# First token group in the feed-forward's PSUM banks, last tiles of a piece written straight into its stage, and 8 of 31 convolution taps of two groups on TensorE

### What does this kernel compute?

```python
def mixer_block(h, hist_b, hist_c, spatial_fn, w_in, a_ln_g, a_ln_b, ws_tril, a_bias,
                b_conv_w, b_conv_b, b_ln_g, b_ln_b, c_conv_w, w_out):
    z = h @ w_in
    za_u, za_v, zb_a, zb_g, zc_b, zc_c, zc_x = jnp.split(z, list(s), axis=-1)
    v = layernorm(jax.nn.gelu(za_v), a_ln_g, a_ln_b)
    ya = jax.nn.gelu(za_u) * spatial_fn(v, ws_tril, a_bias)      # 8 heads, 128 x 128
    glu = zb_a * jax.nn.sigmoid(zb_g)
    xb = jnp.concatenate([hist_b, glu], axis=1)
    yb = causal_dwconv(xb, b_conv_w) + b_conv_b                  # 31 taps, 256 channels
    yb = jax.nn.silu(layernorm(yb, b_ln_g, b_ln_b))
    xc = jnp.concatenate([hist_c, zc_c * zc_x], axis=1)
    yc = zc_b * causal_dwconv(xc, c_conv_w)                      # 3 taps
    y = jnp.concatenate([ya, yb, yc], axis=-1) @ w_out
...
x = x + y
x = x + jnp.square(jax.nn.relu(rmsnorm(x, norm2_g) @ w_ff1)) @ w_ff2   # 1024 -> 4096 -> 1024
```

### What was edited?

Group 0's spatial, convolution and output-projection results go to banks 0 to 5 (the helpers `bank_...`), and group 1's projections wait for other evictions than before. For a piece's last group `n2v` writes its transposed norm into `h2T` itself, and the copy by DMA is gone; where f1 units of the piece before still stand at N2, it comes behind them. In groups 0 and 1 TensorE does taps 0 to 7 of the convolution as 16 fp32 matmuls with diagonal matrices, which ScalarE builds at the start in free slots of `h2T`; VectorE does the other 23 and adds the two sums (`combine`). VectorE's order in group 0 is written out (`first_group`), and in group 1 the filling taps at A3 are fewer. Before each `c2` a one-column Silu stands ahead of ScalarE's wait. The diff, cut (left out: the declarations, `h2s_read` without its second branch, and `ps[...]` of `ya`, `ystat`, `ynorm`, `wo` going by the helpers):

```diff
-    c = 0
-    for i in range(k + 1):
-        ng = len(groups1(i))
-        if ng > j:
-            c += (1 if early_tiles(i, j)[1] > 0 else 0) + (1 if j == ng - 1 else 0)
-    return c
+    return sum(1 for i in range(k + 1) if len(groups1(i)) > j and early_tiles(i, j)[1] > 0)
+def straight(m):
+    return ending(m) is not None
+def f1_late(m):
+    return any(u[0] < ending(m) and u[2] == 1 for u in units_at(m + 1, "N2"))
...
     return sum(1 for i in range(m + 1) if ending(i) is None)
+def pe_taps(m):
+    return 8 if m < 2 else 0
+def dve_taps(m):
+    return sum(2 * (31 - pe_taps(i)) for i in range(m))
...
         NCST = 36
+        def bank_sp(m, i):
+            return (2 if m == 0 else 5) + i
+        def bank_c1(m):
+            return 0 if m == 0 else 7
+        def bank_tap(m):
+            return 1 if m == 0 else 3
+        def bank_c2(m):
+            return 1 if m == 0 else 4
+        def bank_wo(m, i):
+            return i if m == 0 else 4 + i
...
-            def copy_h2(k):
-                m = last_group(k)
-                t0, n = tile0(m) - FT0[k], nt(m)
-                if k > 0:
-                    sp.wait_ge(S.p_f1, b1(k))
-                sp.wait_ge(S.a_nv, NC(qn2(m) + 1))
-                sp.dma_start(out=h2T[:, t0:t0 + n, :, :].rearrange("p t c n -> p t (c n)"),
-                             in_=h2s[:, 0:n, :, :].rearrange("p t c n -> p t (c n)")).then_inc(S.h2l[len(groups1(k)) - 1], 16)
             def load_gb(l, i):
...
             def second_norm(m):
-                if ending(m) is None:
+                if not straight(m):
                     store_h(m)
-                else:
-                    copy_h2(ending(m))
...
                 pe.wait_ge(S.a_nv, NC(qn1(m) + 1))
-                if m > 0:
+                if m == 1:
+                    pe.wait_ge(S.a_gv, 2)
+                if m > 1:
                     pe.wait_ge(S.d_ya, 2 * m - 1)
...
                 pe.wait_ge(S.win[1], 32 * (ly(m) + 1))
-                if m > 0:
+                if m == 1:
+                    pe.wait_ge(S.a_u, 1)
+                if m > 1:
                     pe.wait_ge(S.d_ya, 2 * m)
...
                 pe.wait_ge(S.win[2], 32 * (ly(m) + 1))
-                if m > 0:
+                if m == 1:
+                    pe.wait_ge(S.a_nv, NC(qn1(1) + 1))
+                    pe.wait_ge(S.a_hl, 2)
+                if m > 1:
                     pe.wait_ge(S.d_wo, 2 * TI(m))
...
-                    if i == 0:
+                    if m == 0:
+                        pe.wait_ge(S.d_bd, 4)
+                    elif i == 0:
                         pe.wait_ge(S.a_gv, TI(m + 1))
...
                 pe.wait_ge(S.d_wo, 2 * TI(m + 1))
...
                     pe.wait_ge(S.d_g, m + 2)
+                if m == 0:
+                    pe.wait_ge(S.a_nv, NC(qn1(1) + 1))
                 if isamp(m):
...
+            def taps(m):
+                pe.wait_ge(S.a_dg, 16)
+                pe.wait_ge(S.d_g, m + 1)
+                pe.wait_ge(S.d_gh, halos(m))
+                if m == 0:
+                    pe.wait_ge(S.a_sel, 4)
+                else:
+                    pe.wait_ge(S.d_wo, 4)
+                for c in range(2):
+                    for k in range(8):
+                        ins = pe.matmul(ps[bank_tap(m)][:, c * 256:(c + 1) * 256], lhsT=dg[2 * k + c], rhs=G[:, c, k:k + 256],
+                                        start=(k == 0), stop=(k == 7))
+                ins.then_inc(S.p_tap, 1)
             def c1(m):
-                pe.wait_ge(S.d_tap, 62 * (m + 1))
-                if m + 1 < NM:
+                pe.wait_ge(S.d_tap, dve_taps(m + 1))
+                if pe_taps(m) > 0:
+                    pe.wait_ge(S.d_cmb, m + 1)
+                if m == 0:
+                    pe.wait_ge(S.d_bb, 8)
+                elif m + 1 < NM:
                     pe.wait_ge(S.a_nv, NC(qn1(m + 1) + 1))
...
                     for c in range(2):
-                        ins = pe.transpose(ps[7][:, tt * 256 + c * 128:tt * 256 + (c + 1) * 128], acc[:, c, tt * 128:(tt + 1) * 128], ident[:])
+                        ins = pe.transpose(ps[bank_c1(m)][:, tt * 256 + c * 128:tt * 256 + (c + 1) * 128], acc[:, c, tt * 128:(tt + 1) * 128], ident[:])
                     ins.then_inc(S.p_ct, 1)
...
                 pe.wait_ge(S.d_yt, TI(m + 1))
-                if hl_of(m) is not None:
+                if m == 0:
+                    pe.wait_ge(S.d_cmb, 1)
+                elif hl_of(m) is not None:
                     pe.wait_ge(S.a_hl, 2 * (hl_count(m) + 1))
...
                     for tt in range(nt(m)):
-                        ins = pe.transpose(ps[4][:, c * n + tt * 128:c * n + (tt + 1) * 128], yt[:, tt, c * 128:(c + 1) * 128], ident[:])
+                        ins = pe.transpose(ps[bank_c2(m)][:, c * n + tt * 128:c * n + (tt + 1) * 128], yt[:, tt, c * 128:(c + 1) * 128], ident[:])
                     ins.then_inc(S.p_yb, 1)
...
                     for half in range(2):
-                        if tt == 0 and half == 1 and m + 1 < NM:
+                        if tt == 0 and half == 1 and 0 < m < NM - 1:
                             pe.wait_ge(S.a_th, m + 2)
-                        if tt == 1 and half == 0 and m + 1 < NM:
+                        if tt == 1 and half == 0 and 0 < m < NM - 1:
                             pe.wait_ge(S.d_g, m + 2)
                         for k in range(8):
-                            ins = pe.matmul(ps[4 + 2 * tt + half][:], lhsT=cat[:, k, tt * 128:(tt + 1) * 128],
+                            ins = pe.matmul(ps[bank_wo(m, 2 * tt + half)][:], lhsT=cat[:, k, tt * 128:(tt + 1) * 128],
                                             rhs=Wout[:, k, half * 512:(half + 1) * 512], start=(k == 0), stop=(k == 7))
...
                 if b == 0 and uh == 0 and hc == 0:
-                    pe.wait_ge(S.h2l[j], 16 * h2_loads(k, j))
+                    if h2_loads(k, j) > 0:
+                        pe.wait_ge(S.h2l[j], 16 * h2_loads(k, j))
+                    if j == len(groups1(k)) - 1:
+                        pe.wait_ge(S.a_nv, NC(qn2(last_group(k)) + 1))
                 if u >= 2:
...
                 else:
-                    pe.wait_ge(S.a_sel, 4)
-                    pe.wait_ge(S.d_bb, 8)
+                    pe.wait_ge(S.d_wo, 4)
                 n = 128 * n_t
...
                 else:
-                    pe.wait_ge(S.d_bd, 4)
+                    pe.wait_ge(S.d_wo, 4)
+                    pe.wait_ge(S.d_cmb, 2)
                 for c in range(8):
...
                     setup(1)
+                if m == 1:
+                    taps(1)
                 units(units_at(m, "A4"))
...
                 spatial(m)
+                if m == 0:
+                    taps(0)
                 units(units_at(m, "B"))
...
-                act.wait_ge(S.p_sp, 2 * (m + 1))
-                act.wait_ge(S.d_ya, 2 * (m + 1))
+                k = ending(m)
+                if k is None:
+                    act.wait_ge(S.p_sp, 2 * (m + 1))
+                    act.wait_ge(S.d_ya, 2 * (m + 1))
+                elif k > 0:
+                    act.wait_ge(S.p_f1, b1(k))
                 for tt in range(nt(m)):
                     act.wait_ge(S.p_nt, NC(qn2(m)) + tt + 1)
-                    act.activation(out=h2s[:, tt, :, :], in_=psb[6 + tt].rearrange("p (c n) -> p c n", c=8), func=AF.Copy
+                    dst = h2s[:, tt, :, :] if k is None else h2T[:, tile0(m) - FT0[k] + tt, :, :]
+                    act.activation(out=dst, in_=psb[6 + tt].rearrange("p (c n) -> p c n", c=8), func=AF.Copy
                                    ).then_inc(S.a_nv, 1)
...
                     act.wait_ge(S.sto, 16 * NSS)
+                act.activation(out=tab[:], in_=mhalf[:, 0:1], func=AF.Silu)
                 act.wait_ge(S.p_yb, 2 * m + 2)
                 for c in range(2):
-                    act.activation(out=cat[:, 4 + c, :n], in_=ps[4][:, c * n:(c + 1) * n], func=AF.Silu, scale=blg(ly(m), c),
+                    act.activation(out=cat[:, 4 + c, :n], in_=ps[bank_c2(m)][:, c * n:(c + 1) * n], func=AF.Silu, scale=blg(ly(m), c),
                                    bias=blb(ly(m), c)).then_inc(S.a_yb, 1)
...
+            def diag(i0, i1):
+                act.wait_ge(S.d_cst, 1)
+                for i in range(i0, i1):
+                    act.activation(out=dg[i], in_=ident[:], func=AF.Copy, scale=bcw(0, i // 2, i % 2)).then_inc(S.a_dg, 1)
             n1s(0)
             n1v(0)
+            diag(0, 8)
             a2(0)
+            diag(8, 16)
             for m in range(NM):
...
                 units(units_at(m, "A4"))
-                if m > 0:
+                late = m > 0 and straight(m - 1) and f1_late(m - 1)
+                if m > 0 and not late:
                     n2v(m - 1)
                 units(units_at(m, "N2"))
+                if late:
+                    n2v(m - 1)
                 av(m, 0)
...
             taps = [0]
+            combined = [0]
...
                 n = 128 * nt(m)
```

(80 more changed lines are left out.)

### What does the profiler show before the change?

How to read it: one execution, slowest core, us unless ns; L and a number is a source line. 1 busy time by engine, 2 the same in 40 slices (tenths; PEclk the granted TensorE clock), 3 DMA queues, 4 the chain that set the end, 5 groups by cost and what they waited for, 6 DMA issues and landing times.

```text
span 1571.0 us, 29696 instructions; the slowest of 8 cores (1553.7 to 1571.0 us)
## 1 busy us (share of the span) xinstructions
PE 1444.7 (92%) x9434; PEld 880.0 (56%) x9434; DVE 980.3 (62%) x2124; ACT 629.2 (40%) x1298; POOL 287.4 (18%) x432
## 2 busy tenths in 40 slices
PE   4659869999999999897999999999998999999997
PEld 3436546567665655555656565656555555545554
DVE  2885668778775755665687666777666674643213
ACT  2224415345343524434335334435345244344333
POOL 5202212111111121310121111111112111112111
PEclk9789999999999999998999999999999999999999
DMA  9998969956788668999656688555576766569992
GB/s 168 183 188 107 181 105 229 185 96 141 108 223 167 121 99 170 160 217 219 142 83 135 96 215 171 127 82 118 83 167 188 134 106 92 106 125 241 138 125 77
DMA packets 169913, 228.57 MB, mean 145 GB/s; under 512 B 7230, under 2 KB 141602, under 8 KB 169762
## 3 DMA queue, kind: packets, MB, share of 16 engines
q0 software_dynamic: 135232, 131.09, 58.3%
q1 hardware_dynamic: 34530, 95.58, 18.5%
HBM read 310.72 MB, written 43.84 MB: 226 GB/s over the span
## 4 chain that ended last, share of the span: by engine, by line
PE 77%; issue 7%; DVE 6%; DMA 6%; ACT 3%; POOL 1%; DVEq 0%; ACTq 0%; POOLq 0%; SPq 0%
PE ps L971 26%; PE ps L956 25%; PE ps L707 11%; PE ps L888 8%; DMA W<-w_ff 3%; PE ps L751 3%; DVE acc L1294 2%; PE ps L803 2%; DVE xn L1307 1%; DMA Win<-w_in 1%; DMA hd<-uv 1%; ACT L1135 1%; PE ps L872 1%; DMA h2T<-uv 1%; DVE XF L1495 0%
## 5 line engine op out<-in xcount | busy, mean ns | idle before, releaser
L956 PE MATMUL ps<-h2T,W 128*128 128x384 bf16 (+1 forms) x3328 | 511.0, 309 | 24.5 <-ACT rlt L1182 12.4
L971 PE MATMUL ps<-W,aT 128*128 128x512 bf16 x2176 | 492.9, 381 | 3.4 <-DVE XF L1495 2.2
L956 PEld LDWEIGHTS ps<-h2T,W 128*128 128x128 bf16 x3328 | 323.8, 99 | 181.2 <-issue 37.3
L1294 DVE SCALAR_TENSOR_TENSOR acc<-G,cA,acc 128x256 f32<-128x256 f32 x960 | 401.8, 478 | 0.4
L1495 DVE TENSOR_TENSOR XF<-ps,XF 128x512 f32<-128x512 f32 x272 | 187.6, 690 | 285.9 <-PE ps L971 285.3
L971 PEld LDWEIGHTS ps<-W,aT 128*128 128x128 bf16 x2176 | 211.7, 98 | 243.4 <-issue 10.5
L1182 ACT ACTIVATE rlt<-ps 128x384 bf16<-128x384 f32 (+1 forms) x416 | 186.8, 450 | 368.8 <-PE ps L956 368.1
L1611 POOL DMA_DIRECT2D W<-w_ff x224 | 172.4, 773 | 787.5 <-PE ps L971 421.5
L707 PE MATMUL ps<-hT,Win 128*128 128x256 bf16 (+1 forms) x2016 | 235.5, 272 | 12.4 <-DMA Win<-w_in 7.1
L707 PEld LDWEIGHTS ps<-hT,Win 128*128 128x128 bf16 x2016 | 191.7, 100 | 54.5 <-issue 17.3
L1197 ACT ACTIVATE aT<-rlt 128x384 bf16<-128x384 bf16 (+1 forms) x416 | 194.9, 475 | 0.0
(11 more groups left out here) (119 smaller groups left out, 715.6 us busy)
## 6 DMA issues: line engine op xcount, KB each, us to landing
W<-w_ff POOLq DMA_DIRECT2D x224, 512.0 KB, 8.9
XF<-xm SPq DMA_DIRECT2D x34, 512.0 KB, 11.3
xm<-XM SPq DMA_DIRECT2D x16, 1024.0 KB, 4.4
xf<-XF SPq DMA_DIRECT2D x17, 512.0 KB, 8.8
y<-XF SPq DMA_DIRECT2D x17, 512.0 KB, 4.2
XM<-xin SPq DMA_DIRECT2D x8, 1024.0 KB, 9.2
XM<-xf SPq DMA_DIRECT2D x8, 1024.0 KB, 8.8
hd<-uv SPq DMA_DIRECT2D x11, 512.0 KB, 8.6
```

The costliest lines, as they stand in the source:

```text
L956: ins = pe.matmul(ps[u % 2][:, 0:n], lhsT=W[uh][:, c, hc % 4 * 128:(hc % 4 + 1) * 128], rhs=h2T[:, t0:t0 + n_t, c, :], start=(c == 0), sto ...
L971: ins = pe.matmul(ps[2 + u % 2][:], lhsT=aT[:, c, t * 128:(t + 1) * 128], rhs=W[2 + half][:, c, :], start=(c == 0), stop=(c == 7))
L1294: ins = dve.scalar_tensor_tensor(out=dst, in0=src, scalar=bcw(l, k, c), in1=dst, op0=ALU.mult, op1=ALU.add)
```

### How long did it take before?

| | |
|---|---|
| time, median of 3 runs | 1570.14 us (1569.52 to 1574.72) |
| the profiled execution's own time | 1572.64 us |
| its span on the slowest core | 1571.0 us (cores: 1553.7 to 1571.0 us) |
| TensorE (PE) busy | 1444.7 us, 92% |
| VectorE (DVE) busy | 980.3 us, 62% |
| ScalarE (ACT) busy | 629.2 us, 40% |
| chain that ended last | PE 77%, issue 7%, DVE 6%, DMA 6%, ACT 3% |
| TensorE busy from 40 to 60 us | 17.34 of 20 us, granted clock 0.91 |
| from 60 to 80 us | 9.23 of 20 us, granted clock 0.66 |
| from 80 to 100 us | 12.98 of 20 us, granted clock 0.83 |
| from 100 to 120 us | 11.28 of 20 us, granted clock 0.83 |
| from 240 to 340 us | 93.09 of 100 us, granted clock 0.98 |

### Faster or slower?

The edit saved 0.73% of the run time.

The changed kernel takes 1560.18 us (median; 1557.96 to 1562.07) against 1570.43 us for the kernel before (1569.52 to 1574.72) on the same chip: ratio 0.9927, 95% interval 0.9904 to 0.995. One kernel of the experiments, the direct write alone, had two cores at a mean granted clock of 0.958 and 0.957 in its profiled run (the others 0.972 to 0.977) and scatters accordingly (1567.21 to 1579.9 us, and 1567.21 to 1571.19 us in the four runs without such cores), so only the first 160 us of it are read.

The account below looks back on a forecast made before the run. TensorE starves in the first 145 us, where VectorE sets the pace after the input weights. Gains and losses of 5 + 1 - 2 + 4 + 2 + 1 = 11 us gave 1559 us, between 1550 and 1568.

Parts of the forecast that it names:

- The copy: 4 us gained: Second group: the h2T copy took 7.90 us on the chain, but TensorE idled only 3.87 us; 4 us gained.
- n1(1) 5 us earlier: First group: TensorE's transposes of group 1's first norm start near 65 us instead of 70, 5 us gained.
- v 11 us earlier: First group: 32 taps instead of some 59 precede vnorm, so v is ready about 11 us earlier.
- xn of group 1, forecast 7 us earlier: First group: xn of group 1 stands behind 42 taps instead of 59, so it comes about 7 us earlier.
- 16 fp32 matmuls of 128 columns took 3.20 us; at 256 columns 6.4 us: TensorE's taps in the first group: 16 fp32 matmuls estimated at 6.4 us from a row of 3.20 us.
- the 10 us for a slow pace: TensorE's 16 diagonal matmuls would take 10 us at the early stage's slow pace, 0.172 us per projection matmul against 0.109.
- The Silu table load: 1 us: First group: the table load, a 1.19 us gap before the activation, leaves the chain; 1 us gained.
- Second group's taps: a loss of 2 us; then 2 us back from VectorE: TensorE's 6.4 us of matmuls overfill the 4.67 us wait before norm_x(0), losing 2; VectorE's 16 fewer taps leave 2 gained.
- The six later copies and table loads: 1 us together: After the first piece, six copies and table loads hide behind feed-forward units; removing them gains 1 us together.
- Sum 11 us: Whole kernel: the terms 5 + 1 - 2 + 4 + 2 + 1 give 11 us gained, to 1559 us.
- The premise that time saved early carries to the end: TensorE starves in the first 145 us and is over nine tenths busy later, so early savings should last.
- The rival: Diagonal matmuls take 10 us per group, first feed-forward units wait for weights, ending at 1573 us; no separate chance given.

### Why was the prediction right in time and direction, and where its steps missed?

Starts of steps are means of the eight cores in the profiled runs, unless a core is named; a number in brackets is the group of tiles: n1 and n2 are TensorE's transposes of its first and second norm, wo its output projection, c1 the first transpose step of the 31-tap convolution's result. f1 and f2 units are those of the feed-forward.

**The main cause.** The gain is made of two moves, and the first is worth little without the second. Group 0's mixer ends earlier, by the new banks, VectorE's order and the early Silu (no run separates the three): its output projection starts at 78.7 us instead of 85.1, its second norm on TensorE at 98.2 us instead of 103.5. TensorE's taps have no part in that: without them the two started at 78.8 and 93.8 us. And the first piece's last tiles no longer go through a copy by DMA, so the first feed-forward unit starts at 102.6 us instead of 116.0. With the copy put back alone, that unit started at 116.0 us exactly as in the kernel before, with TensorE idle 12.22 us for it on core 3, and the ratio to the kernel before was 0.9991 (0.9973 to 1.0009) instead of 0.9927. With the direct write alone, on the kernel before, it started at 109.2 us; the ratio, 0.9996 (0.9965 to 1.0027), decides nothing. With the direct write kept for the first of the seven pieces only, the ratio was 0.9921 (0.9897 to 0.9945): the whole gain.

**Why the copy couldn't come earlier.** It stood last in SyncE's order, behind 2.1 MB of loads, and the first of them waits for a store. With only its place moved ahead of those loads it was issued at 101.6 us instead of 102.0 and landed at 108.6 us instead of 115.8 (on core 3 in 7.7 us instead of 13.2), the first feed-forward unit started at 108.8 us, and the ratio was 0.9933 (0.9913 to 0.9953). In the kernel before it was issued from that same last place at 107.0 us and landed at 115.6 us, so 5 us of an earlier issue alone gained nothing. That fits the feed-forward weights, of which GpSimd's queue moved 0.13 to 0.62 MB per core beside the copy put back, and in the kernel before nothing on five cores and at most 0.21 MB on the others. But no run took them away, and beside the copy moved ahead they were 0.08 to 0.59 MB, with a landing 4.0 to 8.6 us after issue: the place counts for more. The Trainium skill, DMA: Bandwidth & Descriptors, section "Queues, rings and completion order", says that each DMA engine consumes the descriptors of one queue in ring order; the landings at 115.8 us behind the loads and at 108.6 us ahead of them agree with it.

**"The copy: 4 us gained", from TensorE's 3.87 us of idleness.** This is the term that failed. It was read on one core: the slowest core's wait of 3.87 us was the shortest of the eight in the kernel before; their mean was 5.5 us, and on six of them the 16 matmuls behind the wait then took 3.3 to 3.6 us instead of 1.9. It was too small by itself: the direct write alone cut the stretch from n2(0) to the first unit from 12.5 to 6.2 us. In the whole change the stretch is 4.4 us; there TensorE's taps fill the 4.67 us of waiting ahead of n2(0), the transposes run back to back, and v's projection on the slowest core takes 3.62 us, against this row of before:

```profile
107.17 5.77 PE L751 MATMUL ps<-Win,hT 128*128 128x512 bf16 x16
```

The granted clock around it was 0.56 from 104 to 110 us before, and 1.00 from 98 to 104 us after. With the direct write alone the wait of 4.67 us stayed, and v's projection took 3.7 to 5.8 us by core. More important, the term was added to the others as if it were independent of them. The idle row told how long TensorE waited given how late it came; everything that brought TensorE forward only made the wait longer. With banks and order alone it was 18.33 us on core 3, and n2(0) 9.8 us earlier gave nothing at the first unit. Taken out of the whole change, the direct write costs 13.4 us at the first unit and all of the measurable gain.

**"n1(1) 5 us earlier".** Direction right, 3.2 us measured (68.1 to 64.9); setup, ahead of it, started 1.4 us earlier, by the weights' arrival. The step before it, v 11 us earlier because fewer taps stand ahead, held in its kind and not in its size: the spatial matmuls of group 0 came 7.3 us earlier (64.6 to 57.3), and the slowest core's TensorE, idle 6.68 us for v before, no longer waits for it. xn of group 1, forecast 7 us earlier, held about: without TensorE's taps n1(1) started at 61.7 us, 6.4 us earlier. (VectorE had done all 62 taps ahead of it before, not 59.)

**"16 fp32 matmuls of 128 columns took 3.20 us; at 256 columns 6.4 us".** They took 7.18 and 7.08 us, and the estimate came near by luck: the row was misread. These are two lines of the timeline of before:

```profile
32.44 3.24 PE L932 MATMUL ps<-XF 8*128 8x128 f32 x16
44.34 2.02 PE L932 MATMUL ps<-XF 8*128 8x128 f32 x16
```

The kernel issues eight matmuls there (two times four) and the profile records 16, just as the 16 diagonal matmuls of the changed kernel are recorded as 32. Rightly counted and scaled as the prediction scaled it, the first row gives 12.8 us for 16 matmuls of 256 columns and the second 8.1 us. The first was run at a granted clock of 0.63 (32 to 36 us), the second at 0.94 (44 to 47 us), the taps at 1.00; so the 10 us for a slow pace slowed down a row that was already slow.

**"The Silu table load: 1 us".** TensorE's wait for the Silu result before the first output projection went from 2.54 to 1.26 us. The difference, 1.28 us, is a table load (1283 ns each on the page of before). The Trainium skill, ScalarE: Activation LUTs, section "What ACT_TABLE_LOAD costs", gives about 1283 ns for the load too, and the trace agrees.

**"Second group's taps: a loss of 2 us; then 2 us back from VectorE".** About right in both parts. From wo(0) to n2(0) it took 18.4 us before, 19.5 us after and 15.0 us with no taps on TensorE. VectorE did stand 2.96 us in `combine(1)` for TensorE's taps on the slowest core, and with no taps on TensorE c1(1) came 2.0 us later (136.5 against 134.5 us). What the taps cost there and what VectorE saved nearly cancel: with no taps on TensorE the feed-forward started 3.3 us earlier and the first f2 unit 2.1 us later. The ratio was 0.9938 (0.9912 to 0.9964): no certain difference.

**"The six later copies and table loads: 1 us together".** With the six later copies back the ratio was 0.9921 (0.9897 to 0.9945), so they are worth nothing that can be measured; the later table loads were not measured apart.

**What was not foreseen: 3 us given back at once.** The lead of 13.4 us at the first f1 unit is 11.0 us at n1(2) and 10.3 us at the first f2 unit. The input of group 2 now comes last. The chain of the changed kernel's slowest core (start, duration, piece):

```profile
88.92 11.14 DMA xm<-XM
100.14 0.32 SPq L598
...
101.93 12.33 DMA XM<-xin
114.40 0.12 ACT xn L1121
...
119.21 1.29 DVE xn L1405
120.49 0.14 issue
120.63 1.01 PE ps L839 x8
```

Its buffer must first be stored, then SyncE issues three other loads (two of `XF`, one of the history), then it lands at 114.3 us. ScalarE meanwhile stands 4.79 us in front of the square of that input, in its fixed order, with the feed-forward's evictions behind it; hence TensorE's waits for `rlt`. VectorE's v gives another 2.58 us. The window of the same core shows the price in the clock column, 0.50:

```profile
116.00:122.00 6.00, 4.31 (x29) 3.10 (x28) 4.18 (x7) 3.70 (x10) 0.93 (x2) 0.50 0.81 134
```

All eight cores show that wait for `XM<-xin` (1.7 to 6.3 us); that it is what takes the 3 us is read from the chain, and no run took it away alone. With the copy put back but issued first, where the first f1 unit led by only 7.2 us, ScalarE waited for that input on no core and nothing was lost: the lead at the first f2 unit was 7.5 us.

**"Sum 11 us".** Measured 10.25 us (1570.43 - 1560.18): a sum near the truth from terms that were not, for the copy's term was too small and the 3 us given back were in no term. That the two nearly cancelled is luck. The premise that time saved early carries to the end held: the lead was 10.3 us at the first f2 unit and 13.1 us at wo(8). The cores gained more on average, 14.5 us in the profiled runs (1563.0 to 1548.5), 1.4 us of it by the start of setup. The slowest core gained less, because the cores come apart at the change of layer: wo(8) starts within 8.6 us of each other (635.8 to 644.4), wo(9) within 22 us (716.3 to 738.4), before within 15.7 us (731.8 to 747.5). The waits of the slowest core's TensorE from 640 to 760 us (who waited for what: us in total, times, longest) name it:

```profile
PE ps L1021 <- DMA W<-w_ff: 11.4, 1, 11.4
```

In the kernel before the slowest core waited 7.8 us there; the fastest core of the changed kernel has no such wait. Why some cores get these weights later stays open.

**The rival, diagonal matmuls of 10 us in each group and weights not there in time for an earlier feed-forward, ending at 1573 us.** It didn't happen: the matmuls took 7.18 and 7.08 us, and on no core of the changed kernel does a wait for `W<-w_ff` stand before the first f1 or f2 unit.

### What carries over to other kernels?

A short idle row in front of a transfer tells what the transfer costs only as long as everything else stays; before adding it to other gains, ask when the transfer could land at the earliest, and what stands ahead of it in its issuer's order. Bringing an engine forward may be worth nothing until the DMA that it then waits for is removed or issued sooner. Read such a wait on all cores, for the slowest core can have the shortest. And look at the order of issues first: one small, urgent copy moved ahead of 2 MB of loads gave most of what the direct write gave.

### What did the runs show of the hardware that wasn't expected?

- The same 512 KB copy within the chip's on-chip memory landed 11.5 to 15.7 us after issue behind 2.1 MB of loads of its own queue, and 4.0 to 8.6 us after issue ahead of them (eight cores each), issued at 102.0 and 101.6 us in the mean. The busy share of the DMA engines on core 3 was 1.02 from 104 to 110 us and 0.45 from 110 to 116 us in the first, and 1.05 from 104 to 108 us in the second.
- Behind the same loads but issued 5 us later, at 107.0 us, the copy landed at the same time (115.6 against 115.8 us). GpSimd's queue, with the feed-forward weights, moved 0 to 0.21 MB beside it then, and 0.13 to 0.62 MB beside the earlier one.
- 16 fp32 matmuls of 128 x 128 by 256 columns, recorded as 32 instructions, took 7.18 and 7.08 us on every core, 0.45 us each, on the slowest at a granted clock of 1.00 (57 to 64 us). So the count in a row of fp32 matmuls is twice the kernel's; the fp32 transposes are counted once.
- After TensorE had stood still for 6.14, 12.22 and 18.33 us (core 3) the next 16 f1 matmuls took 3.57, 3.36 and 3.33 us instead of 1.91; in the last case the granted clock in the wait was 0.50, which is 1.2 GHz, the lower of its two levels. So a wait of this kind cost at least 1.4 to 1.7 us more than its length; in the first case the 16 matmuls behind those took 2.68 us instead of 1.91 too.
